# The first projection as three products of rounded numbers and remainders, with head norms and loads moved

## What was changed

1. `in0` is multiplied in three parts: `round_in0` (ScalarE) rounds a unit to fp32r into one of two ring places, `rest_of_in0` (VectorE) puts the remainder in the unit's own place, `pe_in0` does 48 products per pass instead of 16. The rows of x and context are split the same way (`rounded_rows`, `split_rows`).
2. Four ring places hold the rounded units and rows, so that the front's weights have 8 places instead of 12. The first expert's first four units wait for the last products of `in0`.
3. The head norms are spread over units 2 to 8, one at a time; the roots on ScalarE follow.
4. The context is loaded, normed and transposed later, and so are most of the constant table and ten of the sixteen small loads.
5. The bias rows are loaded as 2 rows for each of four groups of partitions instead of 32, over cleared memory.

```diff
-        ctx_n = carve(S, 0, TT, D)
+        ctx_n = carve(S, 18, TT, D)
         ctx_raw = carve(S, 10, TT, D)
...
-        base = [(seat["moe0"] + TAIL * l) % SLOTS for l in range(3)]
+        base = [(TAIL + TAIL * l) % SLOTS for l in range(3)]
         fills, there, seats = [0] * SLOTS, [None] * SLOTS, {}
...
         for g in range(seat["moe0"]):
-            take_seat(g, g % SLOTS)
+            take_seat(g, (g - seat["moe0"]) % TAIL)
         for l, (n, shift) in enumerate(((len(CONV_ORDER), 0), (n_unit - seat["moe1"] - SLOTS * NEXP, SLOTS - TAIL))):
...
         unit_parts_read = ({}, {})
+        in0_hi = [ring_split[:, TAIL + i, :].rearrange("p (k n) -> p k n", k=KD) for i in range(2)]
+        x_hi, c_hi = (ring_split[:, TAIL + i, :].rearrange("p (k s) -> p k s", k=KD) for i in (2, 3))
+        x_lo, c_lo = hT_split[:, :, :], carve(scratch_split[:, :], 44, KD, SEQ)
+        in0_read = {}
+        def in0_lo(u):
+            return ring_split[:, seating(seat[("in0", u)])[0], :].rearrange("p (k n) -> p k n", k=KD)
         release = {}
...
                 unit_done_with(key, name)
+        def pe_in0(pe, u, name, h, parts=None):
+            T, hi, lo = tile(pe, name), in0_hi[u % 2], in0_lo(u)
+            for t in range(TT):
+                for k in range(KD):
+                    if parts and t == 0 and k % 4 == 0:
+                        sig(parts).take(pe)
+                    for i, (ht, wt) in enumerate(((h[0], hi), (h[0], lo), (h[1], hi))):
+                        mm = nc.tensor.matmul(T[:, t * 256:t * 256 + 256], ht[:, k, t * P:(t + 1) * P],
+                                              wt[:, k, :], start=(k + i == 0), stop=(k == KD - 1 and i == 2))
+            done(name, mm)
+            in0_read[u] = (full[place[name][0]], place[name][1])
+            release[seat[("in0", u)]] = in0_read[u]
...
             for j in range(4):
-                eng.dma_start(ada_rows[l][c][32 * j:32 * j + 32, :, :],
-                              src[j:j + 1].to_broadcast([32, 2, 256])).then_inc(load, 16)
+                eng.dma_start(ada_rows[l][c][32 * j:32 * j + 2, :, :],
+                              src[j:j + 1].to_broadcast([2, 2, 256])).then_inc(load, 16)
...
             pe_ada_cols(pe, 0, 0)
-            pe_turn_rows_after(pe, "nc", ctx_n)
             for u in range(10):
-                with_ctx = 3 <= u < 9
-                pe_natural(pe, ("in0", u), f"in0.{u}", hT, KD, 256, last=not with_ctx, need="nx" if u == 0 else None)
-                if with_ctx:
-                    if u == 3:
-                        for b in range(4):
-                            copied(pe, f"nc.{b}")
-                    pe_natural(pe, ("in0", u), f"in0c.{u}", hcT, KD, 256)
+                if u == 2:
+                    pe_turn_rows_after(pe, "nc", ctx_n)
+                sig("in0_split").take(pe)
+                pe_in0(pe, u, f"in0.{u}", (x_hi, x_lo), "x_split" if u == 0 else None)
+                if 3 <= u < 9:
+                    pe_in0(pe, u, f"in0c.{u}", (c_hi, c_lo), "c_split" if u == 3 else None)
                 for i in (2 * u, 2 * u + 1):
...
+            give("row_clear", V.memset(ada_row[:, :, :], 0.0))
             give("cond_clear", V.memset(cond[:, :, :], 0.0))
...
+            def split_rows(name, h, hi, lo):
+                for i in range(2):
+                    half = slice(4 * i, 4 * i + 4)
+                    copied(v, f"{name}.{2 * i}")
+                    copied(v, f"{name}.{2 * i + 1}")
+                    sig("in0_rows_hi").take(v)
+                    give("x_split" if name == "nx" else "c_split",
+                         V.tensor_tensor(lo[:, half, :], h[:, half, :], hi[:, half, :], ALU.subtract))
+            def rest_of_in0(u):
+                q, filled, _ = seating(seat[("in0", u)])
+                v.wait_ge(landed[q], 16 * filled)
+                sig("in0_hi").take(v)
+                W = ring[:, q, :].rearrange("p (k n) -> p k n", k=KD)
+                give("in0_split", V.tensor_tensor(in0_lo(u), W, in0_hi[u % 2], ALU.subtract))
             def rest_of_weights(p, n):
...
             norm_rows(x, xn)
-            v.wait_ge(loads["ctx"], 16)
-            norm_rows(ctx_raw, ctx_n, ss_ctx)
-            v.wait_ge(loads["ada"], 192)
+            v.wait_ge(loads["ada"], 64)
             ada(0, 0)
...
             turned("nx", hT, modulation(0, 0), (0, 2))
-            turned("nc", hcT, modulation(0, 1), (0, 2))
+            split_rows("nx", hT, x_hi, x_lo)
+            rest_of_in0(0)
+            rest_of_in0(1)
+            v.wait_ge(loads["ctx"], 16)
+            norm_rows(ctx_raw, ctx_n, ss_ctx)
             for u in range(9):
-                if u in (4, 8):
-                    ada(0, u // 4)
+                if u == 8:
+                    v.wait_ge(loads["ada0.2"], 64)
+                    ada(0, 2)
+                    v.wait_ge(loads["late"], 16 * N_LATE)
+                    v.wait_ge(loads["table"], 16)
+                    head_norm0(k0[:, 3, :], 3, 1, False)
                 T = product(v, f"in0.{u}")[:, :].rearrange("p (t n) -> p t n", t=2)
...
                 empty(v, f"in0.{u}", V.tensor_copy(dst[:, 0:2, c:c + 256], T))
+                if u < 8:
+                    rest_of_in0(u + 2)
+                if u == 1:
+                    turned("nc", hcT, modulation(0, 1), (0, 2))
+                    split_rows("nc", hcT, c_hi, c_lo)
                 if u == 2:
...
                 if u == 2:
-                    v.wait_ge(loads["table"], 16)
-                    for t in range(TT):
-                        head_norm0(q0[:, t, :], t, 0, True)
-                if u == 5:
+                    v.wait_ge(loads["trig"], 16)
+                if u == 3:
+                    v.wait_ge(loads["ada0.1"], 64)
+                    ada(0, 1)
+                if u in (2, 3):
+                    head_norm0(q0[:, u - 2, :], u - 2, 0, True)
+                if u in (5, 6):
+                    head_norm0(k0[:, u - 5, :], u - 5, 1, True)
+                if u == 7:
                     for c in range(3, 6):
                         copied(v, f"in0c.{c}")
-                    for t in range(4):
-                        head_norm0(k0[:, t, :], t, 1, t < 2)
+                    head_norm0(k0[:, 2, :], 2, 1, False)
             nm, es = (z.rearrange("p (b m) -> p b m", b=2) for z in (nmax, esum))
...
             s.dma_start(x[:, :, :], w["x"][0].rearrange("(t p) d -> p t d", p=P)).then_inc(loads["x"], 16)
-            s.dma_start(ctx_raw, w["ctx"][0].rearrange("(t p) d -> p t d", p=P)).then_inc(loads["ctx"], 16)
-            for c in range(3):
-                load_ada_bias(s, 0, c, loads["ada"])
+            sig("row_clear").take(s)
+            load_ada_bias(s, 0, 0, loads["ada"])
...
             squares(x, xn)
+            def rounded_rows(name, h, hi):
+                for i in range(2):
+                    half = slice(4 * i, 4 * i + 4)
+                    copied(s, f"{name}.{2 * i}")
+                    copied(s, f"{name}.{2 * i + 1}")
+                    sig("in0_rows_hi").give(A.copy(hi[:, half, :], h[:, half, :]))
+            def round_in0(u):
+                if u >= 2:
+                    s.wait_ge(*in0_read[u - 2])
+                q, filled, _ = seating(seat[("in0", u)])
+                s.wait_ge(landed[q], 16 * filled)
+                sig("in0_hi").give(A.copy(in0_hi[u % 2], ring[:, q, :].rearrange("p (k n) -> p k n", k=KD)))
+            trig_at = TABLE["cos"][0]
+            early, rest = slice(P, trig_at + 256), slice(trig_at + 256, TABLE_COLS)
+            sig("gain_ready").take(s)
+            turned("nx", hT, modulation(0, 0), (1, 3))
+            rounded_rows("nx", hT, x_hi)
+            round_in0(0)
+            s.dma_start(ctx_raw, w["ctx"][0].rearrange("(t p) d -> p t d", p=P)).then_inc(loads["ctx"], 16)
+            s.dma_start(table[:, early], w["constants"][:, early]).then_inc(loads["trig"], 16)
+            for c in (1, 2):
+                load_ada_bias(s, 0, c, loads[f"ada0.{c}"])
+            round_in0(1)
             s.wait_ge(loads["ctx"], 16)
             squares(ctx_raw, ctx_n, ss_ctx)
-            sig("gain_ready").take(s)
-            rest = slice(P, TABLE_COLS)
-            s.dma_start(table[:, rest], w["constants"][:, rest]).then_inc(loads["table"], 16)
-            turned("nx", hT, modulation(0, 0), (1, 3))
+            round_in0(2)
+            round_in0(3)
             turned("nc", hcT, modulation(0, 1), (1, 3))
+            rounded_rows("nc", hcT, c_hi)
+            round_in0(4)
             sig("lam_sum").take(s)
...
                     roots(ss, 12)
+                empty(s, f"in0c.{u}", A.copy(k0[:, 2:4, c:c + 256], T))
+                round_in0(u + 2)
+                if u != 4:
                     roots(ss, 12)
-                empty(s, f"in0c.{u}", A.copy(k0[:, 2:4, c:c + 256], T))
+                else:
+                    s.dma_start(table[:, rest], w["constants"][:, rest]).then_inc(loads["table"], 16)
...
```

(47 more changed lines are left out.)

## The program it belongs to

```python
def even_mixer(h, hc, w_in, q_norm, k_norm, lam, subln, w_out, lam_init, cos, sin, ctx_out):
    scale = DIFF_HEAD_DIM ** -0.5
    cuts = [ATTN_QK_W, 2 * ATTN_QK_W, 2 * ATTN_QK_W + ATTN_V_W]      # 768, 1536, 2304; w_in is 1024 x 2560
    q, k, v, f = jnp.split(h @ w_in, cuts, axis=-1)
    q = apply_rope(rmsnorm(qk_heads(q), q_norm), cos, sin) * scale
    k = apply_rope(rmsnorm(qk_heads(k), k_norm), cos, sin)
    ...
    kc, vc = jnp.split(hc @ w_in[:, ATTN_QK_W:2 * ATTN_QK_W + ATTN_V_W], [ATTN_QK_W], axis=-1)
    kc = rmsnorm(qk_heads(kc), k_norm)
    vc = v_heads(vc)
    keys = jnp.concatenate([k, kc], axis=1)
    vals = jnp.concatenate([v_heads(v), vc], axis=1)
    y = merge_even(blocked_diff_attend(q, keys, vals, lam), f, subln, lam_init, w_out)
```

## Baseline

| | |
|---|---|
| time, median of 3 runs | 1798.38 us (1797.5 to 1799.56) |
| profiled execution, its own time | 1792.15 us |
| its span from the first to the last instruction | 1790.0 us |
| mean granted TensorE clock | 0.874 |
| busy: PE, DVE, ACT | 1383.2, 518.0, 330.8 us |
| DMA | 549.53 MB, mean 307 GB/s |

### One profiled run, no edit

How to read it: one execution, slowest core, us unless ns; L and a number is a source line. 1 busy time by engine, 2 the same in 40 slices (tenths; PEclk the granted TensorE clock), 3 DMA queues, 4 the chain that set the end, 5 groups by cost and what they waited for, 6 DMA issues and landing times. The chain is left out here.

```text
span 1790.0 us, 29034 instructions
## 1 busy us (share of the span) xinstructions
PE 1383.2 (77%) x12156; PEld 919.1 (51%) x12156; DVE 518.0 (29%) x1151; ACT 330.8 (18%) x598; POOL 26.7 (1%) x52
## 2 busy tenths in 40 slices
PE   4899997766667677699676667666669879689998
PEld 2788574322323232399433233323238666569997
DVE  1153663110101010256411010101021465345554
ACT  3001432000000000244200000000021323244443
POOL 3000100000000000000000000000000000000000
PEclk9999997998877877899798887878879997889999
DMA  9984787999999999965799999999995320335540
GB/s 330 362 326 183 257 311 280 421 422 422 421 422 422 422 422 422 393 220 181 282 422 422 422 422 422 422 422 422 422 399 176 118 71 4 114 119 187 189 165 24
DMA packets 145794, 549.53 MB, mean 307 GB/s; under 512 B 9614, under 2 KB 78208, under 8 KB 96448
## 3 DMA queue, kind: packets, MB, share of 16 engines
q1 hardware_dynamic: 142336, 542.18, 77.2%
q10 hardware_dynamic: 1824, 4.90, 0.8%
q0 software_dynamic: 1568, 1.51, 0.4%
HBM read 547.50 MB, written 1.05 MB: 306 GB/s over the span
## 5 line engine op out<-in xcount | busy, mean ns | idle before, releaser
L707 PE MATMUL bank<-ring,scratch 128*32 128x256 f32 x3968 | 314.8, 466 | 160.2 <-DMA ring<-in_moe_w_up 111.3
L707 PEld LDWEIGHTS bank<-ring,scratch 128*32 128x32 f32 x3968 | 136.0, 128 | 323.4 <-DMA ring<-in_moe_w_up 172.1
L730 PE MATMUL bank<-ring,scratch 128*32 128x256 f32 x2048 | 163.0, 467 | 57.3 <-DMA ring<-in_moe_w_down 42.4
L495 PE MATMUL bank<-ring,hT 128*128 128x256 f32 (+1 forms) x832 | 187.2, 385 | 6.7 <-DMA ring<-in_attn_w_in 5.4
L495 PEld LDWEIGHTS bank<-ring,hT 128*128 128x128 f32 x832 | 159.8, 195 | 31.6 <-DMA ring<-in_attn_w_in 5.9
L601 PE MATMUL bank<-scratch_split,ring_split 128*128 128x256 f32 x1344 | 162.7, 283 | 9.3 <-DVE scratch_split L1495 5.8
L601 PEld LDWEIGHTS bank<-scratch_split,ring_split 128*128 128x128 f32 x1344 | 161.7, 194 | 11.4 <-issue 8.2
L1362 DVE COPY scratch<-bank 128x256 f32<-128x256 f32 x32 | 13.6, 425 | 453.9 <-PE bank L716 453.9
L730 PEld LDWEIGHTS bank<-ring,scratch 128*32 128x32 f32 x2048 | 68.1, 130 | 146.5 <-DMA ring<-in_moe_w_down 74.7
L1392 DVE TENSOR_TENSOR ring_split<-ring,ring_split 128x2048 fp32r<-128x2048 f32 x48 | 110.0, 2293 | 75.7 <-ACT ring_split L1887 75.6
L1869 ACT ACTIVATE scratch<-bank 128x256 f32<-128x256 f32 x32 | 12.3, 384 | 505.9 <-PE bank L707 505.9
(11 more groups left out here) (391 smaller groups left out, 1233.2 us busy)
## 6 DMA issues: line engine op xcount, KB each, us to landing
ring<-in_moe_w_up SPq DMA_DIRECT2D x128, 1024.0 KB, 26.8
ring<-in_moe_w_down SPq DMA_DIRECT2D x128, 1024.0 KB, 26.5
ring<-in_moe_w_gate SPq DMA_DIRECT2D x120, 1024.0 KB, 25.2
ring<-in_ada_w SPq DMA_DIRECT2D x48, 1024.0 KB, 9.7
ring<-in_w_ff SPq DMA_DIRECT2D x32, 1024.0 KB, 5.3
ring<-in_conv_w_in SPq DMA_DIRECT2D x12, 1024.0 KB, 11.9
ring<-in_attn_w_in SPq DMA_DIRECT2D x10, 1024.0 KB, 14.2
ring<-in_w_in SPq DMA_DIRECT2D x7, 1024.0 KB, 12.0
```

Of the source, the lines that this page charges most:

```text
L495: mm = nc.tensor.matmul(T[:, t * 256:t * 256 + width], lhs[:, k, t * P:(t + 1) * P], W[:, k, :], start=(k == ks[0]), stop=(k == ks[-1]))
L707: mm = nc.tensor.matmul(GU[32 * j:32 * j + 32, m * 256:(m + 1) * 256], xs[:, k % 2, 16 * k - k % 2 * 16:16 * k - k % 2 * 16 + 32], W[:, (k ...
L730: mm = nc.tensor.matmul(Y[32 * g:32 * g + 32, 0:256], actT[:, b, 32 * j:32 * j + 32], W[:, b * D + g * 256:b * D + (g + 1) * 256], start=( ...
```

## Measured

The kernel now needs 1.5% less time.

The changed kernel took 1769.47 us (median of 4, 1764.34 to 1772.68) against 1797.94 us before (median of 4, 1794.38 to 1799.56): ratio 0.9848, 95% interval 0.9832 to 0.9864, so 28.5 us or 1.5% faster. The profiled executions took 1768.24 and 1792.15 us, 23.9 us apart; their spans 1766.4 and 1790.0 us.

What follows compares the result with a forecast made beforehand. The prediction took TensorE to bound layer 0's first projection: 20 us from shorter passes less 5 us of waiting, with the start unchanged, gives 15 us and a little more, so 1782 us, range 1767 to 1795.

Steps and rivals of the forecast that it cites:

- TensorE bounds the stage: In the first 250 us, where layer 0's first projection runs, TensorE was claimed to be what ends last.
- a pass of 48 rounded products is 1.26 us shorter than one of 16 float32 products: First projection: passes of 5.81 us instead of 7.07 us, sixteen passes giving back 20 us of TensorE time.
- The new chain of rounding and subtraction ahead of the first product: Before the first product: rounding on ScalarE and subtraction on VectorE were claimed to add about 5 us.
- the lighter start: Ahead of the modulation weights: some 1.7 MB less of bias rows and context, taken as about 5 us back.
- 5 us of TensorE waiting within the stage: First projection: late transposed context, late key norms and VectorE's waits, charged as an estimated 5 us of TensorE waiting.
- The gain goes through to the end: Behind the first projection: what remains, 15 us, was claimed to pass through the attention and the experts' weights.
- The other side, 1805 us: First projection: VectorE's waits add up in series and four fewer ring places eat the saving; 1805 us, slower given 0.08.

## Review

### Why the prediction was right, and where its sum was off

The main cause of the outcome: the sixteen passes of the first projection (a pass is the products of 256 weight columns with x or with the context) took 1.25 us less each on average, 20 us in all. TensorE paid hardly any new waits for it, since loads were moved out of the start, which gave back what the new rounding and subtraction cost there, and the norms were spread. With the products put back to float32 the kernel kept 9.8 us of gain (ratio 0.9946); with the products kept, but loads and norms put back, it gained nothing that could be measured (0.9984, 0.9966 to 1.0001); all together gave 28.5 us (0.9848). The gain was forecast at 15 us or a little more (1782 us); it came out larger, for the reasons below.

- *TensorE bounds the stage, and a pass of 48 rounded products is 1.26 us shorter than one of 16 float32 products.* Right: a unit with two passes and its `ada` products took 13.37 us instead of 15.87 us, 1.25 us per pass, 20 us for sixteen. The first two passes differ: the first took 7.8 us instead of 7.5, at a granted clock of 0.50 (1.2 of 2.4 GHz) in its first 4 us, behind the 9.18 us that TensorE now waits at the start; the second took 5.9 us, where before it took 8.7, with a granted clock of 0.59 in its first 4 us, behind a wait of 5.38 us. In float32 one product of 256 columns took 7.07 / 16 = 0.442 us, in a pass of rounded numbers (13.37 us less 1.86 us up to the next pass, halved) 5.75 / 48 = 0.120 us, 3.7 to one. The Trainium skill, "FP8 and Floating Point Precision", section TensorE Precision Notes, says that true FP32 makes four passes through the array; the 3.7 to one of the trace is near that, though a ratio of times does not show the passes themselves.
- *The new chain of rounding and subtraction ahead of the first product costs 5 us and the lighter start gives 5 us back, so the start stays.* Right: the first product began at 42.89 us instead of 43.63 us. The modulation columns came 5.5 us earlier, and from them to the first product it took 4.7 us longer.
- *5 us of TensorE waiting within the stage.* This is the term that was mis-sized. Once the stage ran, TensorE waited 0.8 us for the last key norm and 0.26 us for one remainder; the context's transposes, now inside it, took 2 us. With the norms put back into two bursts (1779.6 us against 1792.31 us before on that chip) attention began 11.5 us later than in the changed kernel, and the longest wait, 5.32 us, stood behind the query norms, not the key norms. I had priced a risk that the spread norms remove.
- *What was left out:* before, the second pass waited 5.38 us for its weights, which came in beside the constant table and the small loads. That wait is gone, and with the loads alone put back (1781.91 us against 1792.31 us) the second pass waited again (3.71 us, for the remainder of a unit that had landed late); which of the loads does it was not tried. 20 us of the passes, 5.4 of this wait and 0.7 at the start, less 2 of transposes and 1 of waits, are 23 us, and the trace shows 23.3 us up to the attention.
- *The gain goes through to the end.* Right: attention began 23.3 us earlier and the span was 23.6 us shorter.
- *The other side, 1805 us: waits for roundings, roots and the late context add up, and four places of the ring fewer eat the saving.* Waits of this kind exist: with loads and norms put back TensorE waited 18.3 us for remainders (9.4 us in the changed kernel), the gain was gone, and attention began at 188.0 us, later than the 186.0 us before. The smaller ring was not tried by itself; with float32 products and the smaller ring, loads and norms moved, the kernel was still 9.8 us faster than before.

Open: the medians are 28.5 us apart and the profiled executions 23.9 us, with the one of before 6 us below its median. A second measurement of the same kernel gave 0.982 (0.9786 to 0.9855), 28.6 us by the medians. With loads and norms put back, too, the median was 2.9 us below the kernel before (an interval that reaches none) although attention began 2.0 us later. So a few microseconds may be gained behind the attention. No trace places them: from the first score of the attention to the end the seven profiled executions took 1600.5 to 1608.9 us, the one of before 1604.0 and the two of the changed kernel 1603.7 and 1606.1.

### What to carry to other kernels

Three products of rounded numbers took TensorE less time here than one in float32 (5.75 against 7.0 us per pass), but they put a rounding and a subtraction per weight unit on engines that had slack only between their bursts. Before making the bounding engine faster, list what its neighbours do in long bursts and what loads stand ahead of the first unit, and move these in the same change; here the moves by themselves gave about a third of the whole (9.8 of 28.5 us) and the products without them nothing that could be measured. Tried alone, the products would have been given up.

### What the runs showed of the hardware

- After an idle stretch TensorE's granted clock was 0.50 (1.2 of 2.4 GHz) for some microseconds, so that a wait cost more than its own length: behind a wait of 5.32 us 32 `ada` products took 3.64 us instead of 1.93. The first pass of the changed kernel, behind a wait of 9.18 us, took 7.8 us, its first 4 us at a granted clock of 0.50, and later ones 5.8.
- Issuing a load of the constant table took 2.13 us on ScalarE's queue (40.81 to 42.94 us), with the loads put back where they were; the activation behind it began at 42.98 us. The kernel before issued the same table in one piece in 0.36 us; why the second of two pieces took so much longer was not tried.
